# The high part of an operand moved from VectorE into ScalarE's affine sequence at three layer boundaries

### What does this kernel compute?

```python
for i in range(DEPTH):
    mod = (cond @ ada_w[i] + ada_b[i])[:, None, :]
    shift1, scale1, gate1, shift2, scale2, gate2 = jnp.split(mod, 6, axis=-1)
    h = rmsnorm(x, norm1_g[i]) * (1.0 + scale1) + shift1
    ...
    x = x + gate1 * y
    h = rmsnorm(x, norm2_g[i]) * (1.0 + scale2) + shift2
    x = x + gate2 * swiglu(h, f_w_in[i], f_w_out[i])
return rmsnorm(x, final_g)
```

### What does the change do?

ScalarE makes `h_hi` from `hf` itself, right behind the affine pair of each piece and after waiting for that pair's own semaphore. VectorE no longer casts and no longer waits for `half_f`; it waits for `half_hi` and subtracts. Pieces, order and buffers stay.

```diff
@@ scalar, part_operand
-                last.then_inc(half_hi if shift is None else half_f, 1)
+                if shift is None:
+                    last.then_inc(half_hi, 1)
+                    return
+                last.then_inc(half_f, 1)
+                affine_seen[0] += 1
+                act.wait_ge(half_f, affine_seen[0])
+                nc.scalar.activation(h_hi[:, k0:k1, tok], hf[:, k0:k1, tok], ACT.Copy).then_inc(half_hi, 1)
+
+            affine_seen = [0]
@@ vector, part_operand
                 if shift is not None:
-                    v_.wait_ge(half_f, affined[0] + 1)
-                    affined[0] += 1
-                    ve.tensor_copy(hi, hf[:, k0:k1, tok]).then_inc(half_hi, 1)
                     v_.wait_ge(half_hi, n)
                     ve.tensor_tensor(lo, hf[:, k0:k1, tok], hi.bitcast(F32), ALU.subtract).then_inc(half_lo, 1)
                     return
@@ vector
-            affined = [0]
```

### Where does the old version spend its time?

One profiled execution on the slowest core, in us unless ns is written; L12 is line 12 of the kernel. 1 busy time (PEld: TensorE's weight loads), 2 busy tenths in 40 slices (PEclk: granted clock), 3 DMA queues, 4 the chain that ended last, 5 costly groups with the idle time before them and its releaser, 6 DMA issues.

```text
span 1154.6 us, 13079 instructions
## 1 busy us (share of the span) xinstructions
PE 1033.8 (90%) x4856; PEld 850.4 (74%) x4856; DVE 793.4 (69%) x1145; ACT 541.4 (47%) x869; POOL 112.7 (10%) x116
## 2 busy tenths in 40 slices
PE   2699679999999965789999999899999989999997
PEld 2578457788878854677788878688878768888886
DVE  6778996787768879957755575655654546777653
ACT  1444462744443362545644433557454437545442
POOL 2100760000000046500000000100000000000000
PEclk9999879999999997999999999899999989999999
DMA  8797622697879655323766685376543336665551
GB/s 303 230 320 264 207 79 73 192 306 253 271 276 326 234 175 180 125 68 110 247 184 183 204 299 177 119 237 195 154 125 110 128 109 187 190 187 177 175 195 38
DMA packets 137078, 219.84 MB, mean 190 GB/s; under 512 B 9107, under 2 KB 77960, under 8 KB 137016
## 3 DMA queue, kind: packets, MB, share of 16 engines
q1 hardware_dynamic: 135728, 216.05, 57.6%
q0 software_dynamic: 960, 2.86, 0.9%
q10 hardware_dynamic: 328, 0.12, 0.0%
HBM read 217.94 MB, written 1.05 MB: 190 GB/s over the span
## 4 chain that ended last, share of the span: by engine, by line
PE 73%; DVE 16%; DMA 5%; ACT 4%; issue 2%; POOL 1%; SPq 0%; DVEq 0%; POOLq 0%; ACTq 0%
PE bank L1659 13%; PE bank L1661 13%; PE bank L1660 13%; PE bank L1674 5%; PE bank L1676 5%; PE bank L1675 5%; DVE w_lo L977 3%; DMA ada<-in_ada_w 3%; PE bank L1704 2%; PE bank L1705 2%; PE bank L1706 2%; DVE ada_acc L998 2%; ACT w_hi L575 2%; DVE wgt L1272 1%; PE bank L1759 1%
## 5 line engine op out<-in xcount | busy, mean ns | idle before, releaser
L977 DVE TENSOR_TENSOR w_lo<-raw,w_hi 128x1024 fp32r<-128x1024 f32 x312 | 382.3, 1235 | 254.5 <-ACT w_hi L575 253.2
L575 ACT ACTIVATE w_hi<-raw 128x1024 fp32r<-128x1024 f32 x312 | 327.5, 1059 | 434.2 <-PE bank L1661 256.4
L1659 PE MATMUL bank<-w_hi,h_hi 128*128 128x512 f32 x768 | 308.4, 402 | 6.3 <-DVE h_lo L1047 6.0
L1661 PE MATMUL bank<-w_hi,h_lo 128*128 128x512 f32 x768 | 301.7, 393 | 0.0
L1660 PE MATMUL bank<-w_lo,h_hi 128*128 128x512 f32 x768 | 301.6, 393 | 0.0
L1659 PEld LDWEIGHTS bank<-w_hi,h_hi 128*128 128x128 f32 x768 | 145.9, 190 | 37.4 <-issue 7.9
L1661 PEld LDWEIGHTS bank<-w_hi,h_lo 128*128 128x128 f32 x768 | 145.7, 190 | 31.4
L1660 PEld LDWEIGHTS bank<-w_lo,h_hi 128*128 128x128 f32 x768 | 146.0, 190 | 29.7 <-issue 0.8
L998 DVE SCALAR_TENSOR_TENSOR ada_acc<-ada,cond,ada_acc 128x512 f32<-128x512 f32 x140 | 105.3, 752 | 8.5 <-DMA ada<-in_ada_w 4.8
L1674 PE MATMUL bank<-w_hi,u_hi 128*128 128x512 f32 x216 | 86.1, 399 | 3.5 <-DVE act_u L1302 2.7
L1676 PE MATMUL bank<-w_hi,u_lo 128*128 128x512 f32 x216 | 84.3, 390 | 0.0
(11 more groups left out here) (265 smaller groups left out, 1316.5 us busy)
## 6 DMA issues: line engine op xcount, KB each, us to landing
ada<-in_ada_w SPq DMA_DIRECT2D x96, 512.0 KB, 5.1
raw<-in_f_w_in SPq DMA_DIRECT2D x176, 256.0 KB
raw<-in_w_in SPq DMA_DIRECT2D x46, 512.0 KB
raw<-in_f_w_out SPq DMA_DIRECT2D x44, 512.0 KB
raw<-in_w_up SPq DMA_DIRECT2D x88, 256.0 KB
raw<-in_a_w_qkv SPq DMA_DIRECT2D x24, 512.0 KB
raw<-in_w_down SPq DMA_DIRECT2D x22, 512.0 KB
raw<-in_b_w_qkv SPq DMA_DIRECT2D x12, 512.0 KB
```

The source lines that it names most:

```text
L575: nc.scalar.activation(w_hi[:, m % SPL], raw[:, m % RAW], ACT.Copy).then_inc(hi_done, 1)
L977: ve.tensor_tensor(w_lo[:, m % SPL], raw[:, m % RAW], w_hi[:, m % SPL].bitcast(F32), ALU.subtract).then_inc(lo_done, 1)
L1659: mm(o, hi, w_hi[:, s, k], start=(u == 0 and k == 0), stop=False)
L1661: last = mm(o, lo, w_hi[:, s, k], start=False, stop=(u == 3 and k == 1))
```

### How long did it take before?

| | |
|---|---|
| median of three runs | 1160.98 us (1153.46 to 1162.39) |
| profiled execution | 1156.39 us, span 1154.6 us |
| TensorE busy | 1033.8 us (90%) |
| VectorE busy | 793.4 us (69%) |
| ScalarE busy | 541.4 us (47%) |
| GpSimd busy | 112.7 us (10%) |
| mean granted clock of TensorE | 0.967 |

### Did it help?

Change in run time: +0.66%.

The changed kernel takes 1166.14 us (median of 18 runs, 1162.03 to 1170.88); before takes 1159.01 us (18 runs, 1153.46 to 1163.01). The ratio is 1.0066, 95% interval 1.0048 to 1.0083, so the change costs 5.6 to 9.6 us. The profiled execution took 1164.22 us at a mean granted clock of 0.964.

The account below looks back on a forecast made before the run. The prediction took TensorE (90% busy) to bound the kernel. It added 4.8 us at the two boundaries before a feed-forward and 0.7 us at the middle one to 1161 us: 1166.5 us, 8 in 10 between 1160 and 1172.

Parts of the forecast that it names:

- The price of a piece: Boundaries before a feed-forward: ScalarE's copy of 128x256 estimated at 0.40 us, about 0.5 us per piece with the wait.
- 2.0 us in front of the scaling of block 1, and TensorE follows: Boundaries before a feed-forward: four pieces delay ScalarE's scaling of token block 1 by 2.0 us; TensorE's second transposes follow.
- 0.4 us more for the third piece of block 1: Boundaries before a feed-forward: block 1's third piece comes behind one more split and should cost another 0.4 us.
- Nothing won at the first piece: Boundaries before a feed-forward: the first piece gains nothing, as cast and copy are done at about the same moment.
- 2.4 us for each of the two boundaries: Boundaries before a feed-forward: total cost claimed at each, 2.0 us plus 0.4 us, 4.8 us for both.
- 0.7 us at the middle boundary: Middle boundary: ScalarE's 1.9 us to spare and the vanished held cast pay part of the delay; 0.7 us net cost.
- The way to the other side: Middle boundary's 1.77 us TensorE wait vanishes, squares and splits absorb copies elsewhere: 1159 us; no separate chance given.
- A clock that falls in longer gaps: TensorE's clock falls in the longer gaps; held by the range's upper end, 1172 us; no separate chance given.

### Why was the prediction right?

The forecast was 1166.5 us, 5.5 us more than before, with 8 chances in 10 between 1160 and 1172 us. Measured were 1166.14 us against 1159.01 us, 7.1 us more by the medians, and a ratio of 1.0066, which is 5.6 to 9.6 us. The direction and the main mechanism were right. The cost was sized somewhat too small: 5.5 us lies just below the interval. That the forecast met the measured time within 0.4 us is partly luck, since it started from a median of three runs, 1160.98 us, 2 us above the later median of 18. Inside the sum, terms that were too large stood against ones that were left out.

The main cause is ScalarE's time at the two boundaries before a feed-forward: the change puts a copy and a wait behind each affine pair of an engine that has no pause there. TensorE feels it in two ways.

First, four copies and four waits stand in front of the scaling of token block 1 and the weight split (making the high part of a weight tile) ahead of it. The scaling comes 1.84 us later (6.77 us after the first affine, 4.93 before), and TensorE reaches the second weight chunk 1.84 and 1.80 us later. With the copies of block 0 alone that stretch was 15.92 us, as with all of them (14.11 us before); with every copy made twice it was 18.14 us and the kernel took 1172.64 us, 1.05% more than before. With the wait alone and no copy it was 14.69 us.

Second, the four copies of block 1 delay the weight splits behind them. With those copies alone the stretch was only 14.38 us, but the kernel was as much slower as with block 0's alone: a ratio of 1.0022 each. By the traces of the third boundary, from the first affine to a weight split far behind, block 0's copies cost 1.45 us and block 1's 1.54 us of the whole 3.06 us.

Point by point:

- **The price of a piece.** The prediction took 0.40 us for a copy of 128x256, and with the wait 0.5 us for each piece. The copy took 0.418 us, and a piece added 0.46 us: 0.15 us for the wait, and 0.31 us for the copy, which overlaps its neighbours. With the wait alone the scaling came 0.62 us late, with the copies as well 1.84 us. By the section "What ACT_TABLE_LOAD costs" of the Trainium skill's page "ScalarE: Activation LUTs", an activation with immediate scale and bias takes 186 ns + 0.833 ns per element, which makes an estimate of 399 ns for 256 elements, and neighbours overlap by about 93 ns; the trace agrees, with 418 ns and a next instruction 0.32 us after the copy's start.
- **2.0 us in front of the scaling of block 1, and TensorE follows.** Right in size: 1.84 us. But the reason given, that TensorE's transposes wait for the scaling, was only half of it. The wait of 0.36 us that the prediction read before the change was for VectorE's half of the scaled row, not for ScalarE's. With the scaling moved ahead of the weight split, both waits at the transposes (0.68 and 0.33 us) were gone and TensorE waited 1.05 us for the split tile instead; the stretch stayed at 15.79 us.
- **0.4 us more for the third piece of block 1.** Wrong: TensorE waits for no piece of block 1 at these boundaries. The wait of 0.50 us came at the third piece of block 0, and lies inside the 1.84 us.
- **Nothing won at the first piece.** Right: TensorE starts 1.77 us after the first affine, 1.85 us before.
- **What the sum left out.** The sum gave the weight splits behind block 1 no price. Behind the third boundary, where ScalarE also loads a table and takes a sine between the splits, TensorE waits 0.81 us for a weight tile that it did not wait for before; with block 1's copies alone the same 0.81 us is there. The prediction had 2.4 us for each of the two boundaries. The third cost 3.06 us, and the first 2.04 us against the one profile of before, 2.95 us against a second profile of the same old code there.
- **0.7 us at the middle boundary.** With the change there alone the kernel took 1160.40 us against 1160.56 us, ratio 1.0006 (0.9981 to 1.0030), which neither shows nor excludes 0.7 us. The prediction rightly had slack and a held cast there. But the hold did not go away with the cast. Before, the cast took 1.99 us and the subtraction behind it 1.50 us while GpSimd worked; now it is the subtraction, 1.68 us, and the two weight subtractions behind it, 3.44 us instead of 2.35. TensorE's wait for the operand shrank from 1.77 to 0.74 us, and its next long wait, for VectorE, ended 1.08 us later.
- **The way to the other side** counted on that wait of 1.77 us vanishing and on squares and splits absorbing the copies. They absorb nothing where ScalarE has no pause: its squares started 2.30 us after the first affine, 1.38 us before.
- **A clock that falls in longer gaps** held the upper end of the range. The mean granted clock was 0.959 over 18 runs after and 0.959 over 29 runs of before: no part of it shows.

The traces add up to 2.95 us at the first boundary, 3.06 at the third and 1.08 at the middle one, 7.1 us together, and the timed runs say 5.6 to 9.6 us. The first and the third are well supported. The middle number rests on one profile of each kernel, and there the kernels differ by a microsecond without a pattern: TensorE went on 1.52 us late with the middle boundary alone changed, 1.34 us late with the wait alone, and 0.23 us early with block 1's copies alone. So the middle boundary's share stays open, and that the sum meets the medians so closely is chance.

### What carries over to other kernels?

Moving work from a busy engine to one that is less busy over the span can only help if the receiving engine has a pause in that very stage. Read its timeline from the first instruction of the stage to the last one that TensorE needs, and on to the weights of the next stage. Here there was no gap: 1.84 us of added work in front of the scaling came out as 1.84 us at TensorE, the work behind it came out later as a wait for a weight tile, and another order only changed which instruction TensorE waited for. An engine that waits for its own result pays for the wait as well as for the instruction, here 0.15 us beside 0.31 us.

Do not read a cost of a few microseconds off the spans of two profiles. Compare short stretches between the same two instructions, and check them against a profile in which that part of the code was not changed.

### What did the runs show of the hardware?

- A wait of ScalarE for its own last result costs little but not nothing: four affines that took 1.51 us as a run took 1.65 us with a wait between the pairs.
- VectorE's instructions with operands in SBUF took longer while GpSimd worked at the middle boundary. Before, the cast of 128x256 took 1.99 us (median 0.29) beside a GpSimd product of 128x1024, and the subtraction of 128x256 took 1.50 us (median 0.43) beside a GpSimd sum of 128x512. After, that subtraction took 1.68 us beside the product, and two subtractions of 128x1024 took 3.44 us instead of 2.35 beside the sum. Here taking one instruction out of such a moment handed the hold to the next. With the copies of block 0 alone no cast took over 0.295 us and no subtraction of `hf` over 0.427 us, but the two weight subtractions took 4.05 us: which instruction is held depends on when they meet.
